# Expert items of 32 places on four column tiles instead of 64 on two, with quarter-row scatters

**Profile.** One profiled execution on the slowest core, in us unless ns is written; L12 is line 12 of the kernel. 1 busy time (PEld: TensorE's weight loads), 2 busy tenths in 40 slices (PEclk: granted clock), 3 DMA queues, 4 the chain that ended last, 5 costly groups with the idle time before them and its releaser, 6 DMA issues.

```text
span 1107.3 us, 19313 instructions
## 1 busy us (share of the span) xinstructions
PE 1048.1 (95%) x6471; PEld 654.0 (59%) x6472; DVE 397.4 (36%) x951; ACT 274.7 (25%) x733; POOL 296.4 (27%) x500
## 2 busy tenths in 40 slices
PE   3999999999998999999999999999999999999994
PEld 1677755556666446766565656656656566666641
DVE  3633310665754227632222222222222222222257
ACT  3200003665754005021112111111111111111132
POOL 1000002003531000424343342333434334333412
PEclk9999999999999999999999999999999999999997
DMA  8822245006860008569989999999999999999982
GB/s 331 298 76 76 77 171 184 2 1 232 287 209 1 0 1 313 193 260 385 346 308 412 415 414 414 415 415 410 406 365 363 385 414 413 415 393 413 364 323 94
DMA packets 80436, 304.31 MB, mean 275 GB/s; under 512 B 13398, under 2 KB 15512, under 8 KB 62984
## 3 DMA queue, kind: packets, MB, share of 16 engines
q1 hardware_dynamic: 63480, 268.26, 62.1%
q0 software_dynamic: 16256, 33.08, 8.0%
q10 hardware_dynamic: 656, 2.36, 0.5%
HBM read 290.26 MB, written 33.82 MB: 293 GB/s over the span
## 4 chain that ended last, share of the span: by engine, by line
PE 59%; DMA 2%; DVE 2%; issue 1%; POOL 1%; ACT 1%; SPq 1%; ACTq 0%; POOLq 0%; DVEq 0%
PE bank L1133 27%; PE bank L1140 15%; PE bank L1055 5%; PE bank L1126 3%; DMA arena<-in_w_down 2%; PE bank L1145 2%; PE bank L1189 1%; PE bank L741 1%; PE bank L742 1%; PE bank L1220 1%; POOL arena L592 1%; PE bank L1061 1%; PE bank L1114 0%; DVE arena L2000 0%; DVE arena L2020 0%
## 5 line engine op out<-in xcount | busy, mean ns | idle before, releaser
L1133 PE MATMUL bank<-arena 128*64 128x256 f32 x2880 | 330.7, 381 | 12.6 <-issue 11.1
L1133 PEld LDWEIGHTS bank<-arena 128*64 128x64 f32 x2880 | 247.8, 137 | 118.0 <-issue 62.8
L1989 DVE COPY arena<-bank 128x512 f32<-128x512 f32 x90 | 62.2, 692 | 330.0 <-PE bank L1126 330.0
L1140 PE MATMUL bank<-arena 128*64 128x512 f32 x728 | 176.3, 601 | 1.5 <-DVE arena L1983 0.6
L1494 ACT COPY arena<-bank 128x128 f32<-128x128 f32 x90 | 23.9, 266 | 405.9 <-PE bank L1145 405.9
L607 POOL DMA_INDIRECT arena<-h_rows,arena x93 | 98.2, 1056 | 82.6 <-POOL arena L604 78.0
L615 POOL DMA_INDIRECT y_rows<-arena x91 | 93.2, 1024 | 86.2 <-POOL arena L612 79.7
L790 PE MATMUL bank<-arena 128*128 128x288 f32 x448 | 108.9, 406 | 0.3 <-DVE arena L1636 0.3
L1983 DVE COPY arena<-bank 128x512 f32<-128x512 f32 x91 | 62.9, 692 | 102.1 <-PE bank L1140 102.1
L790 PEld LDWEIGHTS bank<-arena 128*128 128x128 f32 x448 | 85.0, 190 | 24.5 <-issue 1.1
L1140 PEld LDWEIGHTS bank<-arena 128*64 128x64 f32 x728 | 52.1, 136 | 67.2 <-issue 66.4
(11 more groups left out here) (297 smaller groups left out, 1085.7 us busy)
## 6 DMA issues: line engine op xcount, KB each, us to landing
arena<-in_w_gate SPq DMA_DIRECT2D x64, 1024.0 KB, 12.9
arena<-in_w_up SPq DMA_DIRECT2D x64, 1024.0 KB, 16.5
arena<-in_w_down SPq DMA_DIRECT2D x64, 1024.0 KB, 16.1
arena<-in_w_ada SPq DMA_DIRECT2D x8, 2048.0 KB, 11.1
arena<-in_w_in SPq DMA_DIRECT2D x5, 2048.0 KB, 8.0
arena<-in_w_ada SPq DMA_DIRECT2D x8, 1024.0 KB, 18.0
arena<-y_rows SPq DMA_DIRECT2D x4, 2048.0 KB, 14.1
arena<-in_w_out SPq DMA_DIRECT2D x2, 2048.0 KB, 9.9
```

Of the source, the lines that this page charges most:

```text
L1133: last = pe.matmul(bank[0][n * SLOT:n * SLOT + SLOT, 0:2 * P].rearrange("p (g f) -> p g f", f=P), HGT[:, k % 4, k // 4, :], w[:, :, n * P: ...
L1140: last = pe.matmul(bank[3][n * SLOT:n * SLOT + SLOT, :], AE[:, f, :], DN[j][:, f, 512 * n:512 * n + 512], start=(f == 0), stop=(f == 1))
L1989: dve.tensor_copy(hgt, bank[1][:, :]).then_inc(hgt_ready, 1)
```

**Starting point.**

| | us |
|---|---|
| median of 3 runs | 1108.57 (1107.7 to 1109.68) |
| span of the profiled execution | 1107.3 |
| TensorE busy | 1048.1 (95%) |
| VectorE, ScalarE, GpSimd busy | 397.4, 274.7, 296.4 |
| gate and up matmuls (L1133) busy | 330.7 in 2880 records |
| down matmuls (L1140) busy | 176.3 in 728 records |
| turns in and out (L1126, L1145) busy | 54.6 and 30.1 |
| gathers and scatters (L607, L615) busy on GpSimd | 98.2 and 93.2 |
| moved by DMA | 304.31 MB, 80436 packets |

**Task.**

```python
D_MODEL, N_EXPERTS, TOP_K, D_EXPERT = 1024, 64, 6, 256

def moe_ffn(h, p):
    ...                                   # sigmoid scores, group limits, top 6 of 64 experts: eidx, wts
    comb = jnp.sum((eidx[..., None] == jnp.arange(N_EXPERTS)) * wts[..., None], axis=-2)
    g = jnp.einsum('td,edf->tef', h, p['w_gate'])
    u = jnp.einsum('td,edf->tef', h, p['w_up'])
    a = jax.nn.silu(g) * u * comb[..., None].astype(h.dtype)
    routed = jnp.einsum('tef,efd->td', a, p['w_down'])
    shared = (jax.nn.silu(h @ p['w_sg']) * (h @ p['w_su'])) @ p['w_sd']
    return routed + shared
```

**Modification.** Items have 32 places (SLOT) in place of 64. Gate, up and down are each laid on four column tiles of 32 columns, of 128 and 256 columns of output a matmul. A gather fetches 64 half rows and a scatter stores 128 quarter rows. The place of a row is still found by a one-hot product, now over pairs of items, and it is spread to separate index tables for gathers (IDG) and scatters (IDS). VectorE, not GpSimd, copies the index columns. In TensorE's order of an item the two turns stand first, then gate and up, then down of the item before; ScalarE stages the next rows before Silu.

```diff
-SLOT = 64
+SLOT = 32
+PLACE = 2 * SLOT
 NI = NE + T * TOPK // SLOT
-IC = NI + 4
+IC = 96
-NONE = 1 << 14
+NONE = 1 << 15
...
-        HG = [at(a_tmp + 512 * i, 512) for i in range(2)]
-        YO = [at(a_tmp + 1024 + 512 * i, 512) for i in range(2)]
+        HG = [at(a_tmp + 512 * i, 512)[0:2 * SLOT] for i in range(2)]
+        YO = [at(a_tmp + 1024 + 256 * i, 256) for i in range(2)]
         HGT = at(a_tmp + 2048, 4, 2, SLOT)
-        HGS = at(a_tmp + 2560, 512)
-        SI = at(a_tmp + 4224, P)
-        AC = at(a_tmp + 4352, P)
+        HGS = at(a_tmp + 2560, 512)[0:2 * SLOT]
+        SI = at(a_tmp + 4224, P)[0:2 * SLOT]
+        AC = at(a_tmp + 4352, P)[0:2 * SLOT]
         AE = at(a_tmp + 4480, 2, SLOT)
...
-        IDX = at(take(2 * IC), 2, IC, dt=U32)
+        IDG = at(take(2 * IC), IC, 2, dt=U32)[0:2 * SLOT]
+        IDS = at(take(2 * IC), IC, 2, dt=U32)
         ICUR = at(take(4), 4, dt=U32)
...
-        PLACES = rt(SLOT)
+        PLACES = rt(PLACE)
+        ROWI = rt(IC, dt=U32)[0:PLACE]
+        TOKI = rt(IC, dt=U32)[0:PLACE]
...
             for g in range(2):
-                pool.iota(RECI[:, :, 3 * g:3 * g + 3], pattern=[[2 * P * YK, NT], [2, 3]], base=8 * g - NONE, channel_multiplier=2 * YK)
+                pool.iota(RECI[:, :, 3 * g:3 * g + 3], pattern=[[4 * P * YK, NT], [4, 3]], base=16 * g - NONE, channel_multiplier=4 * YK)
             pool.iota(ITEMS, pattern=[[1, IC]], base=0, channel_multiplier=0, allow_small_or_imprecise_dtypes=True)
-            chain(pool.iota(PLACES, pattern=[[1, SLOT]], base=0, channel_multiplier=0, allow_small_or_imprecise_dtypes=True))
...
             h2_halves = h2_rows.rearrange("t (h d) -> (t h) d", h=2)
-            y_halves = y_rows.rearrange("t (h d) -> (t h) d", h=2)
-
-            def gather(i, x, column):
-
-                pool.tensor_copy(ICUR[:, x:x + 1], column).then_inc(cur_tok, 1)
-                pool.wait_ge(cur_tok, i + 1)
-                pool.sem_inc(pool_mark)
-                pool.indirect_dma_start(HG[x], None, h2_halves, bass.IndirectOffsetOnAxis(ap=ICUR[:, x:x + 1], axis=0),
+            y_quarters = y_rows.rearrange("t (q d) -> (t q) d", q=4)
+
+            def gather(x, column):
+
+                pool.indirect_dma_start(HG[x], None, h2_halves, bass.IndirectOffsetOnAxis(ap=column, axis=0),
                                         bounds_check=2 * T - 1, oob_is_err=False).then_inc(gathered[x], 16)
 
-            def scatter(i, x):
-
-                pool.tensor_copy(ICUR[:, 2 + x:3 + x], IDX[:, 1, bass.ds(i, 1)]).then_inc(cur_row, 1)
-                pool.wait_ge(cur_row, i + 1)
-                pool.sem_inc(pool_mark)
-                pool.indirect_dma_start(y_halves, bass.IndirectOffsetOnAxis(ap=ICUR[:, 2 + x:3 + x], axis=0), YO[x], None,
-                                        bounds_check=2 * T * YK - 1, oob_is_err=False).then_inc(scattered[x], 16)
-
-            gather(0, 0, IDX[:, 0, 1:2])
-            gather(1, 1, IDX[:, 0, 2:3])
-
+            def scatter(x, column):
+
+                pool.indirect_dma_start(y_quarters, bass.IndirectOffsetOnAxis(ap=column, axis=0), YO[x], None,
+                                        bounds_check=4 * T * YK - 1, oob_is_err=False).then_inc(scattered[x], 16)
+
+            gather(0, IDG[:, 1, 0:1])
+            gather(1, IDG[:, 1, 1:2])
+
+            pool.wait_ge(idx_ready, 2)
             pool.wait_ge(yo_ready, 1)
             for x in range(2):
-                pool.indirect_dma_start(y_halves, bass.IndirectOffsetOnAxis(ap=IDX[:, 1, 0:1], axis=0), YO[x], None,
-                                        bounds_check=2 * T * YK - 1, oob_is_err=False).then_inc(scattered[x], 16)
+                scatter(x, IDS[:, 0, 0:1])
             pool.wait_ge(hg_staged, 1)
-            gather(2, 0, IDX[:, 0, 3:4])
+            gather(0, IDG[:, 2, 0:1])
             with pool.Fori(0, pairs) as g:
                 for x in range(2):
                     i = g * 2 + x
-                    pool.wait_ge(hg_staged, i + 2)
+                    pool.wait_ge(cur_tok, i + 1)
                     pool.sem_inc(pool_mark)
-                    gather(i + 3, 1 - x, IDX[:, 0, bass.ds(i + 4, 1)])
+                    gather(1 - x, ICUR[0:2 * SLOT, 1 - x:2 - x])
                     pool.wait_ge(yo_ready, i + 2)
                     pool.sem_inc(pool_mark)
-                    scatter(i, x)
+                    scatter(x, ICUR[:, 2 + x:3 + x])
             pool.wait_ge(yo_ready, pairs * 2 + 2)
             pool.sem_inc(pool_mark)
-            scatter(pairs * 2, 0)
+            scatter(0, ICUR[:, 2:3])
...
-                for half in range(2):
-                    last = pe.matmul(bank[7][half * SLOT:half * SLOT + SLOT, 0:IC], OHP[t % 2][:, k, :], OHI[t % 2][:, k, :], start=(u == 0), stop=(u == NT * TOPK - 1))
-                last.then_inc(oh_done, 1)
+                pe.matmul(bank[7][0:PLACE, 0:IC], OHP[t % 2][:, k, :], OHI[t % 2][:, k, :], start=(u == 0), stop=(u == NT * TOPK - 1)).then_inc(oh_done, 1)
...
                 for c in range(4):
-                    last = pe.transpose(bank[1][:, c * P:c * P + P], HGS[:, c * P:c * P + P], IDENT)
+                    last = pe.transpose(bank[1][:, c * 2 * SLOT:c * 2 * SLOT + 2 * SLOT], HGS[:, c * P:c * P + P], IDENT[0:2 * SLOT, 0:2 * SLOT])
                 last.then_inc(hgt_done, 1)
 
             def gate_up(j):
                 for k in range(KC):
-                    w = GUE[j][:, :, k, :]
-                    for n in range(2):
-                        last = pe.matmul(bank[0][n * SLOT:n * SLOT + SLOT, 0:2 * P].rearrange("p (g f) -> p g f", f=P), HGT[:, k % 4, k // 4, :],
-                                         w[:, :, n * P:n * P + P], start=(k == 0), stop=(k == KC - 1))
+                    for n in range(4):
+                        w = UE[j] if n < 2 else GE[j]
+                        last = pe.matmul(bank[0][n * SLOT:n * SLOT + SLOT, 0:P], HGT[:, k % 4, k // 4, :], w[:, k, n % 2 * P:n % 2 * P + P],
+                                         start=(k == 0), stop=(k == KC - 1))
                 last.then_inc(gu_done, 1)
 
             def down(j):
                 for f in range(2):
-                    for n in range(2):
-                        last = pe.matmul(bank[3][n * SLOT:n * SLOT + SLOT, :], AE[:, f, :], DN[j][:, f, 512 * n:512 * n + 512], start=(f == 0), stop=(f == 1))
+                    for n in range(4):
+                        last = pe.matmul(bank[3][n * SLOT:n * SLOT + SLOT, 0:256], AE[:, f, :], DN[j][:, f, 256 * n:256 * n + 256], start=(f == 0), stop=(f == 1))
                 last.then_inc(dn_done, 1)
 
             def turn_out():
 
-                pe.transpose(bank[2][:, 0:P], AC, IDENT).then_inc(at_done, 1)
-
-            def item(i, j, before, ahead=None):
+                pe.transpose(bank[2][:, 0:2 * SLOT], AC, IDENT[0:2 * SLOT, 0:2 * SLOT]).then_inc(at_done, 1)
+
+            def item(i, j, before, ahead=None, loaded=None):
 
                 pe.wait_ge(hgt_ready, i + 1)
-                pe.wait_ge(ac_ready, i + 1)
-                gate_up(j)
-                after = pe.value_load(START[0:1, bass.ds(ahead, 1)], min_val=1, max_val=NI) if ahead is not None else None
-                turn_out()
                 pe.wait_ge(hg_staged, i + 2)
                 pe.sem_inc(pe_mark)
                 turn_in()
+                pe.wait_ge(ac_ready, i + 1)
+                pe.sem_inc(pe_mark)
+                turn_out()
+                if loaded is not None:
+                    pe.wait_ge(*loaded)
+                    pe.sem_inc(pe_mark)
+                gate_up(j)
+                after = pe.value_load(START[0:1, bass.ds(ahead, 1)], min_val=1, max_val=NI) if ahead is not None else None
                 pe.wait_ge(ae_ready, i + 1)
                 pe.wait_ge(yo_ready, i + 1)
                 pe.sem_inc(pe_mark)
@@ -1174,9 +1174,7 @@
                 lo = pe.value_load(START[0:1, bass.ds(e, 1)], min_val=0, max_val=NI - 1)
                 hi = pe.value_load(START[0:1, bass.ds(e + 1, 1)], min_val=1, max_val=NI)
                 for j in range(count):
-                    pe.wait_ge(exp_ld[j], (turns + 1) * 48)
-                    pe.sem_inc(pe_mark)
-                    after = item(lo, j, (j + NS - 1) % NS, e + (j + 2) if j < count - 1 else None)
+                    after = item(lo, j, (j + NS - 1) % NS, e + (j + 2) if j < count - 1 else None, (exp_ld[j], (turns + 1) * 48))
                     with pe.If_lt(pe.to_reg(lo + 1), pe.to_reg(hi)):
                         with pe.Fori(lo + 1, hi) as i:
                             item(i, j, j)
...
 
             act.wait_ge(h2_stored, 16 * NT)
-            act.activation(AC, IDENT, ACT.Copy, scale=0.0).then_inc(ac_ready, 1)
+            act.activation(AC, IDENT[0:2 * SLOT], ACT.Copy, scale=0.0).then_inc(ac_ready, 1)
             act.wait_ge(start_ready, 1)
             pairs = act.value_load(START[0:1, NE + 1:NE + 2], min_val=1, max_val=NI // 2)
 
...
                     act.wait_ge(at_done, i + 1)
```

(57 more changed lines are left out.)

**Effect.** Run time went up by 22.3%.

The changed kernel takes 1358.02 us (median of 4 runs, 1349.43 to 1360.42) against 1109.12 for the kernel before; the ratio is 1.2228, with a 95% interval from 1.2199 to 1.2257. It is 249 us slower. The profiled execution took 1356.39 us, its span is 1354.4 us.

A forecast was written before the change was run, and what follows sets the result against it. The prediction took the gather's path to bound the expert loop: 140 items at about 4.4 us are 616 us, 45 more than 571; less 5 for one-hot and transfer waits and 15 for faster gathers, 1133 us, range 1080 to 1180.

The forecast's parts named there:

- the path of the gathers: Expert loop, scatter then gather on GpSimd until rows reach ScalarE: two items about 8.5 to 9.5 us, 4.3 to 4.7 each.
- TensorE's item: Expert loop on TensorE: gate/up about 1.9 us, down about 1.0, turns 0.5; 3.4 to 4.1 us an item, 140 items.
- the forecast's other terms: Gather path over two items: down's end to the gather's start about 2.4 us; staging, Silu and product another 1.1.
- savings that did not come: Taken off the expert loop's time: 5 us for shorter one-hot and fewer transfer waits, 15 us for a faster gather.
- the packets of an item stay about as many: Expert loop's DMA queues: packets per item about unchanged, quarter rows doubling the scatter's, beside weights that already fill the queues.
- The 15 us that it took off for a faster gather: Expert loop: gathers run faster when the DMA queues have holes, returning 15 us.
- Shorter one-hot products and fewer transfer waits: Shorter one-hot work and fewer waits for transfers were to return 5 us of the kernel's time.
- The other side of the forecast: Expert loop: gather lands in 4 us, TensorE holds 3.7 an item, weights at 415 GB/s limit; loop about 540, kernel 1080.

**Why the prediction was wrong.**

The time was forecast at 1133 us, 1080 to 1180; it was 1358. The direction was right, and so was the mechanism named for it, the path of the gathers. Three things failed: the gather's latency was taken too short, the loading of code was not in the sum, and neither was the low clock that follows from both.

**The main cause.** TensorE's work by itself got much shorter, and the kernel lost more than that to idle time and to the low clock that goes with it. The loop ran from 483 to 1057 us, 574 us, and runs from 483 to 1304 now, 821 us. Of these, 142 undisturbed items of 3.20 us are 454; idle time of TensorE is 240 (87 behind gathers, 145 that no engine explains, of which half the loop's code took 123 away, and 8 other); the shared expert's matmuls are 7; the remaining 120 are the items' own work where it ran longer than in an undisturbed item, at the lower clock. The two causes are late gathers and code loading. With both taken away (no gathers in the loop, half the loop's code) the same four-tile items took 1085 us, 273 less than the changed kernel.

**TensorE's item (forecast 3.4 to 4.1 us, 140 items): nearly right, a little too long.** There are 142 items, and an undisturbed one takes 3.20 us where the old one took 6.10. The items' own work thus falls from 549 to 454 us, 95 less. The sum of the forecast set 140 new items against the whole old loop of 571 us, of which the 90 old items are only 549; the other 22 us it left out.

**The gather's path (forecast 4.3 to 4.7 us an item): the mechanism right, the term mis-sized.** A gather is issued behind the scatter of an item and must be back within two items. The forecast took 5 to 6 us for it, from its start until the rows are there. In the changed kernel eight of the nine gathers in the chain of waits from 560 to 700 us take 5.3 to 8.4 us. The cleanest measure is the changed kernel with one copy of an item's code for each expert where it had two: code loading is gone there and the late gathers are left, and in the same stretch of its chain they take 6.3 to 7.3 us. With the forecast's other terms (2.4 and 1.1 us) that makes, as an estimate, 9.8 to 10.8 us for two items, 4.9 to 5.4 us an item; measured are 739 us for 142 items, 5.2 us each, and 1277 us for the kernel. So the forecast's own mechanism, with the gather's latency as measured, already takes 144 us more than the forecast; 20 of these are savings that did not come, and the low clock (0.84 there) has a share that no run parts from it. TensorE stood 87 us behind gathers in the changed kernel, and 143 us once code loading no longer hid it. Four buffers instead of two cut ScalarE's wait from 283.7 to 15.0 us and gave 82 us back; leaving the gathers out gave 104. The forecast also said that the packets of an item stay about as many; on the software queue they went from 16256 over 90 items to 15296 over 142, which should have helped. The 15 us that it took off for a faster gather did not come.

**Code loading: absent from the forecast.** It took the kernel from 1277 to 1358 us. From the records, TensorE's part of one item is 170 matmuls and weight loads (64 + 64, 16 + 16, 5 + 5) where it was 90, and a turn of the loop holds two copies of it for each of five experts: 1700 where there were 900. The old body stays loaded: from 700 to 1000 us the instruction queue moved nothing. The new one is fetched again in each turn: 119 packets of 16.4 KB against 30, about 7.5 for each of the twelve turns, and TensorE stands 145 us where the profile shows nothing that it waits for, up to 13.6 us at a time; in one such wait, of 11.9 us, all inputs were ready and four packets of code came. One copy of the code for each expert (850 records a turn) brought the packets to 29, the unexplained idle time to 22 us and the kernel to 1277 us. The other way round, the old kernel with two turns written into one body (1800 records) did the same work and took 33 us more, with 78 packets. The Trainium skill, "Runtime: NRT & Kernel Launch", section "Instruction fetch mechanics", says that code comes in blocks of 16 KiB ahead of execution and that a taken branch to code that isn't held stops the engine until it is fetched. The packets of 16.4 KB and the waits, which stand before an item's turns (111 us) and before its gate and up (34 us), agree.

**The clock: absent from the forecast.** Before, the granted clock was 1.00 from 600 to 1000 us. After, it was 0.83, in stretches at its lower level of 1.2 GHz: 64 gate/up records take 1.95 us in an item that follows without a gap (granted clock 1.00) and 3.56 us behind a wait of several us (0.52). It is not the four-tile format: without gathers and with the short body the clock was 1.00 from 600 to 700 us and 0.97 from 600 to 1000. So idle time costs about half as much again here: 240 us idle, 120 us of slower work. The Trainium skill, "TensorE: Matmul & The Clock Gate", Part 1, has the clock at 1.2 GHz when idle and at 2.4 GHz when busy; the two levels of the trace agree.

**Why each cure alone gives so little.** Alone, the short body gave 81 us and the missing gathers 104; both gave 273, 88 more than the sum. Either idle time hides a part of the other (without the gathers the unexplained time grew from 145 to 168 us, without code loading the wait behind gathers from 87 to 143), and either alone keeps the clock down: 0.84 and 0.87 from 600 to 1000 us, against 0.97 with both gone.

**Shorter one-hot products and fewer transfer waits (forecast 5 us back): not seen.** The first gate and up of the loop starts at 483 us in both kernels.

**The other side of the forecast, a stream of weights as the limit at 1080 us,** is nearly what the kernel reaches when both causes are gone: 1085 us, with 416 GB/s from 600 to 700 us and 395 from 600 to 1000; 55 us of idle time that is neither gathers nor code loading stay unexplained there. That kernel leaves the gathers out. With the gathers kept, on four buffers, and the short body it is 1160 us, 48 more than the kernel before, and the DMA engines are full at 372 GB/s. So no kernel here with all its gathers was faster than the one before. Why the weights go slower beside these gathers and scatters is open: the kernel before moved 403 GB/s from 600 to 1000 us with gathers too.

**What to carry to other kernels.**

When items get smaller, whatever an item waits for with a latency that does not shrink with it must be requested more items ahead: two buffers were enough for 6.1 us items and not for 3.2 us ones. Such a latency is best read over many waits: the gather was taken at 5 to 6 us and measured at 6.3 to 7.3, and an item then took 5.2 us where 4.4 was forecast. Count the instructions of a hardware loop's body as well as their time: here finer tiles took an item from 90 records to 170, and the body that no longer stayed loaded was fetched in every turn, beside the weights. Idle time on TensorE is paid for again, since the work behind it runs at the lower clock (120 us behind 240 us idle), so two causes that look small one by one (81 and 104 us) can be worth much more together (273 us).

**What was not expected of the hardware.**

A body of 900 records of TensorE stayed loaded, and so did one of 850; bodies of 1700 and 1800 were fetched anew in each turn, with 7.5 and 8 more packets of 16.4 KB a turn. The waits for code were as long as 13.6 us. Four column tiles of 32 kept pace with their smaller work: 64 gate/up records, with as many weight loads, took 1.95 us, 30 ns each, where a record of twice the places and twice the columns took 114 ns on two column tiles (32 in 3.65 us). From the start of a gather's issue to its rows, the chain of waits from 560 to 700 us shows 2.9 to 8.4 us in one loop.
